# Asking for all input-projection weights first in a hybrid decoder layer, and moving the sample's convolution one group later

**Profile.** One profiled execution on the slowest core, in us unless ns is written; L12 is line 12 of the kernel. 1 busy time (PEld: TensorE's weight loads), 2 busy tenths in 40 slices (PEclk: granted clock), 3 DMA queues, 4 the chain that ended last, 5 costly groups with the idle time before them and its releaser, 6 DMA issues.

```text
span 891.6 us, 13856 instructions; the slowest of 8 cores (882.6 to 891.6 us)
## 1 busy us (share of the span) xinstructions
PE 818.9 (92%) x4546; PEld 425.2 (48%) x4604; DVE 372.5 (42%) x699; ACT 224.4 (25%) x446; POOL 178.7 (20%) x286
## 2 busy tenths in 40 slices
PE   0699869999999999999999999799999999999996
PEld 0345435554555554444455555344444455465552
DVE  1442764785688557724132233212331232322323
ACT  2245234433453234212101110011121121111211
POOL 1741134443452255300011010000100000100001
PEclk9999979999999999999999999899999999999999
DMA  9999302752461777995889799830130030120301
GB/s 218 239 181 173 59 25 76 227 170 73 128 192 61 119 161 166 190 197 142 177 193 184 188 207 159 233 113 2 47 142 1 24 142 1 52 92 1 142 1 71
DMA packets 94680, 110.70 MB, mean 124 GB/s; under 512 B 21842, under 2 KB 76498, under 8 KB 94612
## 3 DMA queue, kind: packets, MB, share of 16 engines
q1 hardware_dynamic: 51780, 69.70, 26.0%
q0 software_dynamic: 37936, 26.74, 22.7%
q10 hardware_dynamic: 4896, 13.37, 4.1%
HBM read 96.36 MB, written 35.72 MB: 148 GB/s over the span
## 4 chain that ended last, share of the span: by engine, by line
PE 78%; DMA 10%; DVE 6%; issue 3%; ACT 1%; POOL 1%; SPq 0%; DVEq 0%; ACTq 0%; POOLq 0%
PE pb L454 56%; PE pb L614 17%; DMA x_s<-xr 3%; DMA w_in<-w_in 2%; DMA xr<-x 2%; PE pT L471 2%; DMA xin<-x 2%; PE pb L568 2%; DMA xr<-x_s 1%; DVE oT L768 1%; DVE rm L814 1%; DVE Ccp L777 1%; DVE u L850 0%; ACT junk L627 0%; DVE ra L812 0%
## 5 line engine op out<-in xcount | busy, mean ns | idle before, releaser
L454 PE MATMUL pb<-h2T,gu 128*128 128x384 bf16 (+1 forms) x1760 | 325.8, 347 | 0.4 <-DVE xr L917 0.4
L454 PEld LDWEIGHTS pb<-h2T,gu 128*128 128x128 bf16 x1760 | 172.1, 98 | 152.6 <-issue 0.9
L931 DVE TENSOR_TENSOR aT<-pb,sgg 128x384 bf16<-128x384 f32 (+1 forms) x110 | 67.2, 611 | 233.3 <-PE pb L454 231.5
L731 ACT ACTIVATE sgg<-pb 128x384 bf16<-128x384 f32 (+1 forms) x110 | 58.6, 533 | 329.1 <-PE pb L454 329.1
L454 PE MATMUL pb<-h1T,w_in 128*128 128x512 bf16 x496 | 116.8, 382 | 0.8
L614 PE MATMUL pb<-wdnB,aT 128*128 128x512 bf16 x464 | 102.1, 379 | 0.6
L981 POOL TENSOR_SCALAR ms<-ss 128x1 f32<-128x1 f32 x51 | 13.4, 263 | 420.0 <-ACT junk L627 418.8
L454 PE MATMUL pb<-w_in,h1T 128*128 128x512 bf16 x371 | 91.9, 396 | 4.9 <-DMA w_in<-w_in 3.3
L938 DVE TENSOR_TENSOR xr<-pb,xr 128x512 f32<-128x512 f32 x68 | 46.8, 691 | 115.6 <-PE pb L614 104.1
L454 PEld LDWEIGHTS pb<-h1T,w_in 128*128 128x128 bf16 x512 | 48.8, 98 | 52.8 <-issue 1.4
L614 PEld LDWEIGHTS pb<-wdnB,aT 128*128 128x128 bf16 x476 | 46.6, 98 | 55.8
(11 more groups left out here) (101 smaller groups left out, 657.9 us busy)
## 6 DMA issues: line engine op xcount, KB each, us to landing
xr<-x_s SPq DMA_DIRECT2D x34, 512.0 KB, 6.2
xr<-x SPq DMA_DIRECT2D x19, 512.0 KB, 5.6
x_s<-xr ACTq DMA_DIRECT2D x17, 512.0 KB, 6.6
x_s<-xr SPq DMA_DIRECT2D x17, 512.0 KB, 5.1
y<-xr SPq DMA_DIRECT2D x17, 512.0 KB, 2.7
xin<-x SPq DMA_DIRECT2D x14, 512.0 KB, 4.5
w_in<-w_in POOLq DMA_DIRECT2D x7, 1024.0 KB, 32.9
gu<-w_gate POOLq DMA_DIRECT2D x11, 512.0 KB, 9.7
```

Of the source, the lines that this page charges most:

```text
L454: ins = pe.matmul(bk[:, 0:N], lhsT=lhsT, rhs=rhs, start=(i == 0), stop=(i == len(chunks) - 1))
L731: act.activation(out=sgg[n % 2][:, 0:N], in_=bk[:, 0:N], func=AF.Silu).then_inc(free_sem(("f", g, fc, 0)), 1)
L931: dve.tensor_tensor(out=aT[:, a_slot(g, fc), 0:N], in0=bk[:, 0:N], in1=sgg[FO[g, fc] % 2][:, 0:N], op=ALU.mult).then_inc(free_sem(("f", g, ...
```

**Timings so far.**

| what | value |
|---|---|
| time, median of the runs | 892.77 us (lowest 891.84) |
| the profiled execution's own time | 893.32 us |
| its span on the slowest core, core 0 | 891.6 us (other cores 882.6 to 888.6) |
| TensorE busy | 818.9 us, 92% of the span |
| VectorE, ScalarE, GpSimd busy | 372.5, 224.4, 178.7 us |
| TensorE's mean granted clock on core 0 | 0.981 |
| GpSimd's queue | 26.74 MB, 22.7% of the DMA engines' time |
| w_in loads | 7 of 1024 KB, median 32.9 us to landing |
| chain that ended last | TensorE 78%, DMA 10%, VectorE 6%, issue 3% |

**Reference program.**

```python
h = rmsnorm(x, norm1_g)
q, k, v, g, bg, cg, xt = split(h @ w_in)             # 7 blocks of 512 columns, 1024 rows
qh, kh = rotary(q, pos), rotary(k, pos) * HD**-0.5   # 4 heads of 128
o, R_new = retention_chunkwise(qh, kh, v, ret_state) # chunks of 128 positions, state carried on
o_ret = silu(g) * groupnorm(o) * ret_gn_g
u = cg * xt
ext = concat([conv_state, u])
conv_new = ext[:, L:]
o_conv = bg * sum(conv_w[j] * ext[:, j:j + L] for j in range(3))
x = x + concat([o_ret, o_conv]) @ w_out
h2 = rmsnorm(x, norm2_g)
x = x + (silu(h2 @ w_gate) * (h2 @ w_up)) @ w_down
y = rmsnorm(x, norm_f_g)
```

**Change tried.** The step list of the first group changes: three `K` stand ahead of the first norm and the other six between the turns; each turn `P0` has a q product `Q0` behind it. The three `C4` products of the sample's convolution leave the first group's list and stand in the second group's, through the new field `{2}`. SyncE waits for a w_in block to land ahead of what it asks for at each of the first five tiles' `Y` step. The table of rotary factors comes in three loads instead of two (tiles 0 to 3, tiles 4 to 15, the sample), the second of them asked for at the fifth `Y`, and x tiles 1 to 4 and the sample's factors are asked for ahead of two small constants.

```diff
-FIRST = ("K0 X0*2 Y0 K0 X0 P0 Y0 X0 K0 P0 Y0 X4 P0 Y0 K0*6 P0 Y4 Q0*3 P4 Q0 Q4 Q0*4 Q4 R0.00 Q0 X1 Q0 R0.01 Q0 Y1 Q0 R0.02 Q4 P1 "
-         "G0 R0.10 G0 Z4 G0 X1 R0.03 G0 Y1 R0.11 G4 R0.04 P1 C0 R0.12 C0*2 X1 C0 R0.20 C4 Y1 R0.13 "
-         "R0.21 C0*2 R0.22 P1 C0 R0.14 C0 R0.30 X1 C0*2 R0.31 R0.23 C0 Y1 C0 R0.32 C4 R0.24 C4 P1 R0.33 ")
-MIDDLE = ("Qn Xm {0} Qn {1} Ym Qn {0} Gn Pm Gn Rn.00 Gn*2 Rn.01 J4 Qn Xm Qn Rn.02 Ym Qn S4 Bo Bo Pm J4 Rn.03 Bo No Rn.10 Bo "
+FIRST = ("K0*3 X0 Y0 P0 Q0 X0 Y0 K0*2 P0 Q0 X0 Y0 K0 P0 Q0 X0 Y0 K0 P0 Q0 X4 Y4 K0*2 P4 Q4 Q0*4 Q4 Q0 R0.00 X1 Q0 R0.01 Q0 Y1 Q0 "
+         "R0.02 Q4 P1 G0 R0.10 G0 Z4 G0 X1 R0.03 G0 Y1 R0.11 G4 R0.04 P1 C0 R0.12 C0*2 X1 C0 R0.20 Y1 R0.13 "
+         "R0.21 C0*2 R0.22 P1 C0 R0.14 C0 R0.30 X1 C0*2 R0.31 R0.23 C0 Y1 C0 R0.32 R0.24 P1 R0.33 ")
+MIDDLE = ("Qn Xm {0} Qn {1} Ym Qn {0} Gn {2} Pm Gn Rn.00 Gn*2 {2} Rn.01 J4 Qn Xm Qn Rn.02 Ym Qn S4 Bo {2} Bo Pm J4 Rn.03 Bo No Rn.10 Bo "
...
-                 .format("S4" if g == 1 else "", "R0.34" if g == 1 else ""))
+                 .format("S4" if g == 1 else "", "R0.34" if g == 1 else "", "C4" if g == 1 else ""))
...
-        cs_in = [sem("cs_in%d" % i) for i in range(2)]
+        cs_in = [sem("cs_in%d" % i) for i in range(3)]
...
-                        dve.wait_ge(cs_in[int(t >= 4)], 16)
+                        dve.wait_ge(cs_in[0 if t < 4 else 2 if t == SMP else 1], 16)
...
             def load_cs(i):
-                part = slice(0, 4) if i == 0 else slice(4, NT)
+                part = (slice(0, 4), slice(4, SMP), slice(SMP, NT))[i]
...
                     sp.wait_ge(hb0_done, i + 1)
+                    if i < 5:
+                        sp.wait_ge(w_in_in[(BK, BV, BG, BC, BX)[i]], 16)
                     if i < 2 or 5 <= i < NT - 2:
                         load_x(i + 5 if i < 2 else i + 2)
                     elif i < 4:
                         load_xr(i - 2)
                     elif i == 4:
+                        load_cs(1)
                         sp.dma_start(out=g2b[:, :], in_=g2b_d).then_inc(g2_in, 16)
...
             load_cs(0)
+            for i in range(1, 5):
+                load_x(i)
+            load_cs(2)
             for dst, src in ((sig[:, :, :], sig_d), (geps[:, :, :], geps_d)):
                 sp.dma_start(out=dst, in_=src).then_inc(decay_in, 16)
-            for i in range(1, 5):
-                load_x(i)
-            load_cs(1)
```

**Estimate beforehand.** TensorE was taken as the bound behind the first hundred microseconds, so gains come only from its earlier waits: 6 to 7 us at the start plus 4 us from the convolution, about 11 us, giving 882 us; range 871 to 891 us.

**Effect.** Slower: a run takes 4.1% more time than it did.

The changed kernel takes 928.93 us (median) against 892.4 us, a ratio of 1.0407 with a 95% interval of 1.0389 to 1.0425: slower by 36 us.

What follows compares the result with a forecast made beforehand.

Steps and rivals of the forecast that it cites:

- Three us a tile, an estimate from a turn and a product: First group's start: q products between turns take three us a tile, so the fifth ends near 38.5 us.
- The start: First q product: q weights land near 24 us, so q products start near 24 us instead of 28.76.
- The k products 4 us earlier: First group's start: with their weights there when the fifth q product ends, k products begin 4 us earlier than 42.43.
- Most of 2.8 us of slow matmuls come back: 31 matmuls from 42.43 us take 9.80 us, 7.0 at the later rate; most of the 2.8 us is regained.
- Four us from moving the sample's convolution: First group's retention: less VectorE work where turns wait 13.5 us for gated outputs; 4 us gain, with much doubt.
- The filler: The sample's convolution as TensorE work: about 10 us leaves the first group and is filler again in the second.
- at 90% from 100 us on: Behind the first hundred microseconds TensorE is busy 90% or more of nearly every slice.
- Loads asked for up front, k earlier: Start: k weights, asked for at 2 us instead of 20, are there for k products 4 us earlier.
- The gated loads are needed much later than they land.: Loads held behind waits land well ahead of their use, so nothing behind 130 us should move.
- Nothing behind 130 us moves: The kernel behind 130 us should keep its timing; all gain comes from before that.
- The strongest way to slower: q weights 8 us late, first group without filler, 899 us: Start and first group: k and v loads delay q weights by 8 us, retention chain lacks filler; about 899 us.

**Why the prediction was wrong.**

I forecast 882 us, 11 us faster; it is 36 us slower. The main cause, shown by experiment: the q product of each tile was put into the common list ahead of the next tile's norm, so that GpSimd and VectorE, which follow the list in order, do not begin the next tile before they have finished the rotary step of this one. The kernel before with this part of the change alone, a q product behind each turn and the next tile's norm behind that, takes 926.91 us, 1.0369 times the kernel before; the whole change is 1.0407 times. The changed kernel with only the norm steps moved ahead of the q products, TensorE's order untouched, takes 912.05 us (ratio 1.0194) and starts its first k product at 49.14 us instead of 74.60; with SyncE's waits for w_in left out as well it takes 904.65 us. So by an estimate from these runs some 24 of the 36 us (928.93 less 904.65) are the norm's place in the list.

- *"Three us a tile, an estimate from a turn and a product", so that the fifth q product ends near 38.5 us.* This is the step that failed. The start was right: the first q product began at 24.74 us. But a tile takes 11.6 us, and the fifth product starts at 71.24. I took the list for TensorE's order and costed TensorE's two steps; each list entry moves a step on every engine that has a share in it. One round is the product (3.6 us), the rotary step (1.3 us on VectorE and 1.4 on GpSimd), the norm's two short steps, the scaling (1.3), the turn (1.0) and its copy (1.0), with the hand-overs between engines.
- *The k products 4 us earlier.* The k weights were in time, as forecast: the first k product waits for no load. It starts 32 us later than before, 74.60 against 42.43.
- *Most of 2.8 us of slow matmuls come back.* In the k products they did: 32 matmuls take 7.96 us, where 31 took 9.80. But the five q products lost more than that: TensorE, idle in most of each round, was granted the lower of its two clock levels (1.2 of 2.4 GHz; a granted clock of 0.50 between 40 and 60 us). By stretch (its length, then busy us and count of TensorE, weight loads, VectorE, ScalarE, GpSimd; granted clock; DMA share; GB/s), of the kernel after and then of the kernel before:

```profile
20.00:40.00 20.00, 8.16 (x24) 2.84 (x24) 2.57 (x3) 2.06 (x3) 4.00 (x6) 0.80 1.12 170
40.00:60.00 20.00, 6.00 (x26) 2.75 (x27) 5.15 (x6) 3.63 (x5) 6.25 (x10) 0.50 1.12 194
60.00:80.00 20.00, 12.80 (x45) 5.14 (x44) 5.79 (x9) 1.52 (x3) 6.34 (x10) 0.68 1.07 197
```

```profile
20.00:40.00 20.00, 13.10 (x71) 6.92 (x72) 10.96 (x14) 8.23 (x11) 16.16 (x23) 1.00 1.03 249
40.00:60.00 20.00, 17.46 (x76) 7.81 (x79) 8.00 (x14) 4.24 (x11) 9.64 (x15) 0.83 1.12 186
60.00:80.00 20.00, 17.60 (x144) 10.65 (x144) 5.50 (x16) 12.45 (x28) 2.45 (x6) 1.00 1.14 177
```

  Where before TensorE did 71 and 76 matmuls it did 24 and 26, at a clock of 0.80 and 0.50; a q product took 3.57 us where it takes 1.89 at the full clock. A turn took 1.01 us where it takes 0.61. So by an estimate from these times about 2.1 of the 11.6 us of a round are the clock's, a consequence of the waits. The Trainium skill, page "TensorE: Matmul & The Clock Gate", section "HAM oscillation — how this bites in real kernels", describes short bursts between waits that each start at the low clock again; the trace agrees, with products of 3.57, 3.57, 3.57 and 3.43 us in a row, though most waits here are for other engines and not for a load.
- *Four us from moving the sample's convolution.* Moved alone it costs about 4 us (ratio 1.0043). The waits that I hoped to shorten went from 13.5 to 11.7 us only: the second group began 5.4 us earlier, but TensorE had little idle time there (3.0 us of waits between 125 and 200 us in the kernel before), so the three products, a wait of 3.0 us on VectorE and some slower matmuls gave more than that back. The filler is smaller than I took it for: three products of 1.95 us each, 5.9 us and not about 10. And the dip of TensorE in the kernel before lies in the fifth and sixth of the 40 slices, at 8 and 6 tenths, not in the fourth to sixth: it reaches to 134 us, so TensorE was not at 90% from 100 us on.
- *Loads asked for up front, k earlier.* What this part is worth is about nothing. With the turns in their old place, the moved convolution and no waits on SyncE it gave 898.74 us (ratio 1.0049), against 898.14 (1.0043) for the convolution alone. The k products came 6.5 us earlier, and v then waited 5.5 us for weights: in the kernel before the DMA engines are busy for eight tenths or more of the time up to about 95 us, and there the new order mostly chose which load is late.
- *"The gated loads are needed much later than they land."* Wrong, and hidden: with the turns in their old place SyncE's waits make an x tile of the next group land at 97 us and TensorE stand for 22 us, and the kernel takes 911.72 us. In the measured kernel ScalarE never waits for that tile, because the loop has made everything else later still.
- *Nothing behind 130 us moves.* Nearly so: on core 0 the second group's first convolution product comes 34.3 us later (212.15 against 177.86) and the span is 33.3 us longer.
- *The strongest way to slower: q weights 8 us late, first group without filler, 899 us.* The q weights were there at 24.74 us. The direction came from a path I had not written down.

What stays open: with the norms ahead and without SyncE's waits, q products between turns still cost about 6 us against q products behind all turns (904.65 against 898.74 us), and these were not split between clock and waits.

**What to carry to other kernels.**

Where all engines follow one list, moving an entry moves it on every engine: before costing a reorder, write down for each engine what now stands ahead of the next tile's first step, and what that waits for. A step whose own inputs are ready but which starts right after a long idle of its engine is the sign in the trace: here the norm, ready at 15.2 us, started at 31.4. And where the DMA engines are full, an earlier request for one load is a later landing for another, so follow the load that was pushed back to its first reader; a second cost can lie hidden behind the first.

**What the runs showed of the hardware.**

Asking early gained little at the end of the queue. With the turns of the changed kernel put back ahead of the q products, and SyncE's waits kept, the two w_out loads were asked for at 26.7 and 27.5 us and took 59.9 and 68.3 us to land; in the changed kernel the same loads were asked for at 67.1 us and later, and took 15.4 to 22.5. So they landed near 87 and 96 us, and near 83 and 90: a request 40 us later, and a landing no later. Part of that may be the other loads: the changed kernel asks for the next group's x tile at 91.9 us, the other at 74.3. The Trainium skill, page "DMA: Bandwidth & Descriptors", section "Issuing engines are not separate DMA queues", says that transfers of all issuing engines share the same 16 DMA engines and interleave; the runs agree, since taking SyncE's waits away from its own loads, with the turns first, made TensorE wait 5.5 us for the v weights, which GpSimd's queue brings; with those waits it had not waited for them.
